# Layout and placement of cached pages, first keys and first scores in an attention decode

## What was changed

A page lies in its slot with one key on each of 128 partitions, where it had two keys on each of 64; the rope rows likewise. A fill has the same bytes, in rows of 1 KB instead of 2 KB. The keys of the first two items, the products with the new keys and the scores of the first item move from `decode` into the last head pair of `attend`. SyncE loads six fills there instead of five, and GpSimd its three pages of four; from fill 4 on ScalarE issues these three pages, two fills per item, between its copies of the transposed probabilities and the next exponential. The page numbers of a fill are read in one group. The rope keys of item n are issued with fill 2n instead of fill 2n+2. GpSimd is left with the queries and six blocks of the output weight.

```diff
-                    sp.dma_start(m.rope_rows[f // 2, 64 * (j % 2):64 * (j % 2) + 64, f % 2, b, j // 2, :],
-                                 io["cache_k_rope"][bass.ds(page, 1)].rearrange("o (p k) c -> p (o k c)", k=2)).then_inc(gathered, 16)
+                    sp.dma_start(m.rope_rows[f // 2, :, f % 2, b, j, :],
+                                 io["cache_k_rope"][bass.ds(page, 1)].rearrange("o p c -> (o p) c")).then_inc(gathered, 16)
...
             stage_free(sp)
-            sp_pages(io, m, sp, 1)
+            sp_pages(nc, io, m, sp, 1)
             scaled(sp)
-            sp_pages(io, m, sp, 2)
+            sp_pages(nc, io, m, sp, 2)
             projected(sp)
-            sp_pages(io, m, sp, 3)
-            sp_pages(io, m, sp, 4)
             sp.wait_ge(gathered, 16 * DEC_BATCH * N_PAGES)
             rope_load(io, m, sp, 0)
+            sp_pages(nc, io, m, sp, 3)
             rope_load(io, m, sp, 1)
+            sp_pages(nc, io, m, sp, 4)
+            sp_pages(nc, io, m, sp, 5)
+            for g in (1, 0):
+                sp.wait_ge(of_ok, seq(PAIRS - 1, g) + 1)
+                o_out(sp, PAIRS - 1, g).then_inc(m.o_last, 16)
...
             stage_free(pool)
-            pool_pages(io, m, pool, 1)
+            pool_pages(nc, io, m, pool, 1)
             store_o(PAIRS - 2, 0)
+            scaled(pool)
+            pool_pages(nc, io, m, pool, 2)
+            projected(pool)
+            pool_pages(nc, io, m, pool, 3)
...
-            last.then_inc(sr_ok, 1)
-            pool.wait_ge(sr_ok, 1)
+            last.then_inc(m.sr_ok, 1)
+            pool.wait_ge(m.sr_ok, 1)
             pool.wait_ge(pj_act, act_count(PAIRS - 1, "ql"))
-            projected(pool)
             queries(nc, m, 0)
-            store_o(PAIRS - 1, 3)
-            scaled(pool)
-            pool_pages(io, m, pool, 2)
-            pool_pages(io, m, pool, 3)
-            store_o(PAIRS - 1, 2)
-            pool_pages(io, m, pool, 4)
-            store_o(PAIRS - 1, 1)
-            store_o(PAIRS - 1, 0)
+            for g in (3, 2):
+                store_o(PAIRS - 1, g)
...
                         project_unit(p + 1, NEXT_AT[n])
+                    if n in NEW_AT and p + 1 == PAIRS:
+                        if n == min(NEW_AT):
+                            pe.wait_ge(m.sr_ok, 1)
+                            pe.wait_ge(pj_act, act_count(PAIRS - 1, "ql"))
+                        new_scores(nc, m, NEW_AT[n])
...
                 transposes(p, NU - 1)
                 if p + 1 < PAIRS:
                     scores(p + 1, 0)
+                else:
+                    cached_scores(nc, m, pe, 0)
                 values(p, 0, 0, 4)
...
                     if not more and n in FIRST_KEYS_AT:
-                        keys_t(nc, dve, m, 0, FIRST_KEYS_AT[n])
+                        keys_t(nc, dve, m, *FIRST_KEYS_AT[n])
...
-LATE_WO = (5, 6, 7)
...
-FIRST_KEYS_AT = {10: (0, 0), 11: (0, 1), 12: (1, 0), 13: (1, 1), 14: "rope"}
 KEY_PARTS = [(0, 0), (0, 1), (1, 0), (1, 1), "rope"]
-
-
-def page_load(io, m, eng, f, some, landed):
-
-    for b, j in some:
-        at = f * 8 + b * 4 + j
-        page = eng.value_load(m.pages[0:1, at:at + 1])
-        rows_, c = slice(64 * (j % 2), 64 * (j % 2) + 64), (b * 2 + j // 2) * 2 * KV_LORA
-        eng.dma_start(m.slot[f % SLOTS][rows_, c:c + 2 * KV_LORA], io["cache_kv_latent"][bass.ds(page, 1)]
-                      .rearrange("o (p k) c -> p (o k c)", k=2)).then_inc(landed, 16)
...
-def pool_pages(io, m, pool, f):
-
-    if f >= 4:
-        pool.wait_ge(m.p_in[f % 4], pool_in(f - 4))
-    page_load(io, m, pool, f, BY_POOL, m.p_in[f % 4])
+NEW_BANK = 3
+NEW_AT = {12: 0, 13: 1, 14: 2, 15: 3}
+FIRST_KEYS_AT = {3 + i: (i // 5, KEY_PARTS[i % 5]) for i in range(10)}
...
+def page_load(nc, io, m, eng, f, some, landed):
+
+    at = f * 8 + some[0][0] * 4 + some[0][1]
+    pages = nc.values_load_multi_w_load_instructions(m.pages[0:1, at:at + len(some)], [eng.engine])[1]
+    for (b, j), page in zip(some, pages):
+        c = (b * 4 + j) * KV_LORA
+        eng.dma_start(m.slot[f % SLOTS][:, c:c + KV_LORA], io["cache_kv_latent"][bass.ds(page, 1)]
+                      .rearrange("o p c -> (o p) c")).then_inc(landed, 16)
...
+def pool_pages(nc, io, m, pool, f):
+
+    page_load(nc, io, m, pool, f, BY_POOL, m.p_in[f % 4])
+
+
+def act_pages(nc, io, m, act, f):
+
+    if f >= 6:
+        act.wait_ge(m.a_in[f % 2], act_in(f - 2))
+    page_load(nc, io, m, act, f, BY_POOL, m.a_in[f % 2])
...
     dve.wait_ge(m.c_in[f % SLOTS], sp_in(f))
-    if b:
+    if b and f < 4:
         dve.wait_ge(m.p_in[f % 4], pool_in(f))
+    elif b:
+        dve.wait_ge(m.a_in[f % 2], act_in(f))
...
+def new_scores(nc, m, q):
+
+    out = m.ps[:, NEW_BANK, 256 + q * N_SAMPLE:256 + (q + 1) * N_SAMPLE]
+    for k in range(KC):
+        nc.tensor.matmul(out, m.qlt[:, k, 2 * q:2 * q + 2, :].rearrange("p b c -> p (b c)"), m.cknew[:, k, :], start=k == 0, stop=False)
+    nc.tensor.matmul(out, m.sr[0:2 * ROPE, q, :, :].rearrange("p b c -> p (b c)"), m.rtnew[:, :], start=False, stop=True).then_inc(m.new_ps, 1)
+
+
+def cached_scores(nc, m, pe, n):
+
+    q = n // STEPS
+    pe.wait_ge(m.qj_ok, q + 1)
+    pe.wait_ge(m.x_ok, 5 * (n + 1))
+    if n >= 2:
+        pe.wait_ge(m.d_ex, n - 1)
+    x = m.xt[n % 2].rearrange("p (j h b c) -> p j h b c", j=KEY_ROWS, h=2, b=2)
+    qj = m.qj[q % 2].rearrange("p (j b c) -> p j b c", j=KEY_ROWS, b=2)
+    for j in range(KEY_ROWS):
+        for b in range(2):
+            for i in range(4):
+                r = slice(32 * i, 32 * i + 32)
+                last = nc.tensor.matmul(m.ps[64 * b:64 * b + 64, i, score_half(n)], qj[r, j, b, :], x[r, j, :, b, :],
+                                        start=j == 0, stop=j == KEY_ROWS - 1)
+    last.then_inc(m.d_sc, 1)
...
-            for i in range(2):
-                sp.wait_ge(m.o_st[i], 16 * 2 * PAIRS)
-            for f in range(5, FILLS):
-                if f == 6:
-                    sp.dma_start(f32(o0[:, 1, :, :]), m.o_blocks[0]).then_inc(o0_in, 16)
+            rope_load(io, m, sp, 2)
+            for f in range(6, FILLS):
                 if f >= SLOTS:
                     sp.wait_ge(pv, f - SLOTS + 1)
-                sp_pages(io, m, sp, f)
-                if f % 2 == 0 and f >= 6:
-                    n = f // 2 - 1
+                sp_pages(nc, io, m, sp, f)
+                if f % 2 == 0:
+                    n = f // 2
                     sp.wait_ge(x_ok, 5 * (n - 1))
                     rope_load(io, m, sp, n)
-            sp.wait_ge(x_ok, 5 * (ITEMS - 2))
-            rope_load(io, m, sp, ITEMS - 1)
+                if f == 10:
+                    for i in range(2):
+                        sp.wait_ge(m.o_st[i], 16 * (2 * PAIRS - 1))
+                    sp.wait_ge(m.o_last, WD_IN + 32)
+                    sp.dma_start(f32(o0[:, 1, :, :]), m.o_blocks[0]).then_inc(o0_in, 16)
...
-            queries(nc, m, 1)
             k = 0
-            for f in range(5, FILLS):
-                if f >= SLOTS:
-                    pool.wait_ge(pv, f - SLOTS + 1)
-                pool_pages(io, m, pool, f)
-                if f >= 9 and f % 4 == 1 and k < LATE_WO[0]:
+            for q in range(1, DPAIRS):
+                if q > 1:
+                    pool.wait_ge(sc, STEPS * (q - 1))
+                    pool.wait_ge(wo_lo, k)
+                queries(nc, m, q)
+                for k in range(k, LATE_WO[0] * q // (DPAIRS - 1)):
                     if k:
                         pool.wait_ge(wo_lo, k)
                     pool.dma_start(wst[:, :], io["w_a_out"][k * P:(k + 1) * P, :]).then_inc(wo_in, 16)
-                if f >= 9 and f % 4 == 2 and k < LATE_WO[0]:
                     pool.wait_ge(wo_in, 16 * (k + 1))
                     nc.gpsimd.tensor_copy(m.wo_hi[:, k, :], wst[:, :]).then_inc(wo_hi, 1)
                     pool.wait_ge(wo_hi, k + 1)
                     nc.gpsimd.tensor_tensor(m.wo_lo[:, k, :], wst[:, :], f32(m.wo_hi[:, k, :]), ALU.subtract).then_inc(wo_lo, 1)
-                    k += 1
-                if f in (15, 23):
-                    q = (f + 1) // 8
-                    pool.wait_ge(sc, STEPS * (q - 1))
-                    pool.wait_ge(wo_lo, k)
-                    queries(nc, m, q)
+                k += 1
...
                 if n + 1 < ITEMS:
-                    scores(n + 1)
-            out_first(0, 3)
+                    cached_scores(nc, m, pe, n + 1)
+            out_first(0, 4)
             values(ITEMS - 1)
-            out_first(3, 6)
+            out_first(4, 7)
             latent_out(DPAIRS - 1)
-            out_first(6, 8)
+            out_first(7, 10)
...
+            act_pages(nc, io, m, act, 4)
+            act_pages(nc, io, m, act, 5)
             exp(0)
             for n in range(ITEMS):
                 probs_t(n)
+                for f in range(2 * n + 6, min(2 * n + 8, FILLS)):
+                    if f >= SLOTS:
+                        act.wait_ge(pv, f - SLOTS + 1)
```

(88 more changed lines are left out.)

## The program it belongs to

```python
def mla_attend_sample(q_nope, q_rope, c_kv, k_r, cache_kv_latent, cache_k_rope, page_table, w_a_uk, w_a_uv):
    past_c = cache_kv_latent[page_table].reshape(b, -1, KV_LORA)      # 32 pages of 128 keys x 256
    past_r = cache_k_rope[page_table].reshape(b, -1, QK_ROPE)         # 128 keys x 32
    q_lat = jnp.einsum('bqhd,chd->bqhc', q_nope, w_a_uk)
    sc_past = (einsum('bqhc,bkc->bhqk', q_lat, past_c) + einsum('bqhd,bkd->bhqk', q_rope, past_r)) * ATTN_SCALE
    sc_new = (einsum('bqhc,bkc->bhqk', q_lat, c_kv) + einsum('bqhd,bkd->bhqk', q_rope, k_r)) * ATTN_SCALE
    sc_new = jnp.where(causal, sc_new, -jnp.inf)
    p = softmax(concatenate([sc_past, sc_new], -1))
    o_lat = einsum('bhqk,bkc->bqhc', p[..., :n_past], past_c) + einsum('bhqk,bkc->bqhc', p[..., n_past:], c_kv)
    return jnp.einsum('bqhc,chd->bqhd', o_lat, w_a_uv)
```

## Where the time went without the edit

| | |
|---|---|
| median of 3 (lowest to highest) | 1579.05 us (1576.88 to 1584.47) |
| profiled execution, its span | 1583.12 us, 1581.4 us |
| busy TensorE / VectorE / ScalarE / GpSimd over the span | 96% / 59% / 35% / 18% |
| `decode`, from its first matmul to the start of `mix` | 491.73 to 701.0 us |

### Profiler output for the unedited kernel

How to read it: one execution, slowest core, us unless ns; L and a number is a source line. 1 busy time by engine, 2 the same in 40 slices (tenths; PEclk the granted TensorE clock), 3 DMA queues, 4 the chain that set the end, 5 groups by cost and what they waited for, 6 DMA issues and landing times. The chain is left out here.

```text
span 1581.4 us, 32270 instructions
## 1 busy us (share of the span) xinstructions
PE 1523.6 (96%) x11757; PEld 1382.7 (87%) x11757; DVE 933.9 (59%) x1723; ACT 551.8 (35%) x1188; POOL 281.4 (18%) x508
## 2 busy tenths in 40 slices
PE   8999999999996888899999999999999999999998
PEld 8988888888885565577899999999999999999996
DVE  5676666666665666537765554455555445555547
ACT  5465665555661222232242212130221213022136
POOL 2011011110144466100011202031120203112000
PEclk9999999999997989899999999999999999999999
DMA  6112111111134888643132012020201202020003
GB/s 230 42 41 55 41 40 37 29 39 37 32 94 135 222 223 223 174 131 110 40 94 68 28 52 66 27 66 13 66 28 52 66 27 66 13 66 29 24 27 121
DMA packets 124097, 117.75 MB, mean 74 GB/s; under 512 B 38879, under 2 KB 98461, under 8 KB 123856
## 3 DMA queue, kind: packets, MB, share of 16 engines
q1 hardware_dynamic: 116256, 94.66, 20.7%
q0 software_dynamic: 7296, 20.40, 4.7%
q10 hardware_dynamic: 432, 1.21, 0.2%
HBM read 106.08 MB, written 14.34 MB: 76 GB/s over the span
## 5 line engine op out<-in xcount | busy, mean ns | idle before, releaser
L2088 PE MATMUL banks<-act_hi,up_hi 128*128 128x352 f32 (+2 forms) x1040 | 335.8, 323 | 0.7 <-PEq L1659 0.7
L2090 PE MATMUL banks<-act_hi,up_lo 128*128 128x352 f32 (+2 forms) x1040 | 335.7, 323 | 0.0
L2089 PE MATMUL banks<-act_lo,up_hi 128*128 128x352 f32 (+2 forms) x1040 | 335.4, 323 | 0.0
L2088 PEld LDWEIGHTS banks<-act_hi,up_hi 128*128 128x128 f32 x1040 | 195.6, 188 | 1.0 <-issue 0.9
L2089 PEld LDWEIGHTS banks<-act_lo,up_hi 128*128 128x128 f32 x1040 | 195.8, 188 | 0.0
L2090 PEld LDWEIGHTS banks<-act_hi,up_lo 128*128 128x128 f32 x1040 | 195.6, 188 | 0.0
L2391 DVE TENSOR_TENSOR o_t<-o_t,banks 128x352 f32<-128x352 f32 x240 | 121.0, 521 | 95.2 <-PE banks L2090 95.0
L2370 DVE SCALAR_TENSOR_TENSOR conv_out<-conv_in,conv_now,conv_out 128x1072 f32<-128x1072 f32 x42 | 64.6, 1539 | 185.4 <-ACT conv_out L2244 185.4
L1103 DVE TENSOR_REDUCE neg_max<-banks 128x1 f32<-128x896 f32 (+7 forms) x128 | 96.7, 756 | 110.4 <-PE banks L875 109.3
L2088 PE MATMUL banks<-gated_hi,down_hi 128*128 128x352 f32 x480 | 156.1, 325 | 0.0
L2089 PE MATMUL banks<-gated_lo,down_hi 128*128 128x352 f32 x480 | 154.5, 322 | 0.0
(11 more groups left out here) (342 smaller groups left out, 3130.3 us busy)
## 6 DMA issues: line engine op xcount, KB each, us to landing
weight_stage<-in_w_f_up SPq DMA_DIRECT2D x44, 512.0 KB, 4.7
page_slot<-in_cache_kv_latent SPq DMA_DIRECT2D x100, 128.0 KB, 4.1
down_stage<-in_w_f_down SPq DMA_DIRECT2D x22, 512.0 KB, 4.2
page_slot<-in_cache_kv_latent POOLq DMA_DIRECT2D x60, 128.0 KB, 4.2
rope_rows<-in_cache_k_rope SPq DMA_DIRECT2D x256, 16.0 KB, 2.0
o_blocks<-o_t POOLq DMA_DIRECT2D x32, 128.0 KB, 2.3
rope_slot<-rope_rows SPq DMA_DIRECT2D x16, 256.0 KB, 5.9
z<-in_x_prompt SPq DMA_DIRECT2D x8, 512.0 KB, 3.5
```

The costliest lines, as they stand in the source:

```text
L2088: nc.tensor.matmul(o, ws[0], xs[0], start=first, stop=False)
L2089: nc.tensor.matmul(o, ws[0], xs[1], start=False, stop=False)
L2090: return nc.tensor.matmul(o, ws[1], xs[0], start=False, stop=last)
```

## Measured

The kernel now needs 2.6% less time.

The changed kernel takes 1539.55 us (median; 1538.91 to 1540.37) against 1579.47 us (1576.88 to 1584.47) before: ratio 0.9744, 95% interval 0.9719 to 0.9768, 40 us less. The profiled executions have spans of 1581.4 and 1538.7 us, 42.7 us apart.

A forecast was written before the change was run, and what follows sets the result against it. The prediction took late rope keys, then transfers at 236 GB/s, to bound the loop, where no engine is full. 18 us there plus 7 us net at the hand-over made 25 us less: 1554 us, range 1538 to 1572.

The forecast's parts named there:

- 18 us in the loop of sixteen items: Cached attention loop: 10.3 us per item on average instead of 11.5, so 15 x 1.2 = 18 us less.
- 7 us at the hand-over: Hand-over to cached attention: first exponential some 12 us earlier, 5 us lost lengthening the last head pair, 7 us net.
- An item is held back by rope keys that come late; what remains is transfers at 236 GB/s, 10.3 us an item.: Loop: VectorE's 22.6 us of rope-key waits go; 2.36 MB at 236 GB/s takes 10.0 us, 10.3 expected per item.
- Rows of 1 KB are as fast as rows of 2 KB.: Page transfers in the loop: packets of 1 KB in place of 2 KB were taken as equally fast.
- ScalarE's issues pass while TensorE makes the next scores.: Loop: six issues on ScalarE, at about 0.9 us, pass while TensorE makes the next scores.
- the contrary case of 7.6 us for six: Loop: issues meet a full queue, smaller packets move slower, 12.6 us an item, hand-over gains nothing: 1595 us; slower 0.07.

## Review

### Why the prediction was right in direction and too small

It forecast 1554 us (25 us less), from 18 us in the loop of sixteen items and 7 us at the hand-over to it. Measured were 1539.55 us, 40 us less: faster, inside the range of 1538 to 1572 by 1.6 us. In the profiled executions the hand-over (up to the first exponential) gave 6.2 us and the loop 36.4. That the time still fell into the range is in part luck. Without the layout, which the sum put at nothing, the rest of the change measured about 18 us (1565.03 us, ratio 0.9885), less than the 25 forecast; and in that rest stands the move of issues off GpSimd, which had no term either.

The main cause is the layout of the cached pages. A page's transfer that writes 128 partitions with 1 KB rows moves faster than one that writes 64: in the same 85 us of the loop 302 GB/s against 253 with everything else kept, at busy shares of the transfer engines of 0.94 and 1.04. With the layout alone put back the kernel took 1565.03 us: 22 us of the 40 are lost (ratio to before 0.9885 instead of 0.9744), and the loop takes 158.8 us instead of 136.2. The layout alone in the old kernel took 1564.70 us, 1.06% or about 17 us less. With rows of 1 KB on 64 partitions the kernel took 1565.80 us and moved 231 GB/s, against 253 for rows of 2 KB there, so the row length is not what helps. The Trainium skill's page "SBUF — State Buffer", section "Door 1: The DMA port swizzle", says that 64 neighbouring partitions reach 8 of the 16 ports into SBUF, and gives 196 GB/s for partitions 0 to 63 against 328 for all 128, measured at 1 MiB. The runs agree in direction, and their own step decides here: it is smaller, 253 to 302 GB/s, in a kernel whose pages of 128 KB go in turn to the lower and the upper half of the partitions.

Step by step:

- *An item is held back by rope keys that come late; what remains is transfers at 236 GB/s, 10.3 us an item.* The diagnosis was half of it, and the size was wrong. 236 GB/s at a share of 0.90 was taken as what transfers reach, but it was what they reached in the old layout. The item became 9.08 us, under the 10.0 us which that rate allows. With the rope keys issued early alone, in the old kernel, the time was 1570.63 us, a gain of about 9 us (ratio 0.9942): VectorE's 44.8 us of waits for rope keys gave way to 36.4 us of waits for pages. With all else of the change kept and the rope keys late again, the loop lost 4.8 us; the kernel took 1546.67 us, a ratio (0.9762) that cannot be told from that of the full change.
- *Rows of 1 KB are as fast as rows of 2 KB.* On 64 partitions they were slower, 231 GB/s against 253, though the kernel took the same time within the noise (1565.80 and 1565.03 us). Above all it was the wrong question: the same edit doubles the partitions that each transfer writes, and there was the largest part of the gain, 22 us in a sum that held nothing for it. This is the step that failed.
- *ScalarE's issues pass while TensorE makes the next scores.* In the loop they did. Six issues in a row took ScalarE 3.6 to 4.7 us, 0.6 to 0.8 each where about 0.9 was taken; the contrary case of 7.6 us for six did not come. For three of the fifteen later items the profile names a transfer as what ended ScalarE's wait for the maximum, but in two of them the maximum had ended only 0.03 us before the exponentials began. In the third it was ready at 555.14 us, ScalarE's issues ended at 555.64, and the exponential began at 555.82. Timeline of the changed kernel:

```profile
552.84 2.80 ACTq L1224 DMA_DIRECT2D head_weights_stage<-in_cache_kv_latent  x3
...
554.98 0.16 DVE L1594 TENSOR_TENSOR neg_run_max<-neg_run_max,neg_new_max 128x1 f32<-128x1 f32 x1
...
555.82 1.11 ACT L1527 ACTIVATE d_probs<-banks,neg_run_max 128x1024 f32<-128x1024 f32 x1 [5.15 <-DMA head_weights_stage<-in_cache_kv_latent]
```

- *What moving three pages of a fill away from GpSimd gives* had no term in the sum. With them back on GpSimd the kernel took 1557.39 us and lost 15 us of the 40 (ratio 0.9840), though the transfers keep their speed: the issues stand behind GpSimd's layout of queries, and three of the fifteen items then take 15.3 to 16.4 us. About 2 us in each of two of these are not the issue: the last step of the maximum took 1.93 and 2.19 us there, where it took 0.16 in most items. The Trainium skill's page "DMA: Bandwidth & Descriptors", section "Issuing engines are not separate DMA queues", says that transfers of all issuers run on the same 16 engines and that another issuer saves only issue time. The trace agrees on the rate (317 and 321 GB/s, worked out to a full share); what was saved here is the time for which GpSimd was busy with other work.
- *The hand-over, 7 us net.* Measured 6.2. Products and scores left the start of the loop; the last head pair's final product with the inverse sums moved from 486.09 to 492.82 us (6.7 us, where 5 were allowed), and from there to the first exponential it took 7.4 us instead of 20.4 (12.9 less, where 12 were forecast). The size was nearly met, although ScalarE's first six page issues, for which the forecast took nothing here, stand ahead of that exponential: its maximum was ready at 496.05 us and it came at 500.25, and with GpSimd issuing the pages it came at 496.02.

The parts do not add up: 22, 15, 3 and 6 us are more than 40, which fits that each of the layout, the issuer and the rope order shortens a wait that the others shorten too. The hand-over was read from the two traces, not undone by itself. Nor was the reading of a fill's page numbers in one group: SyncE's five issues took 4.2 us before, 3.6 with the new layout alone, 3.1 with everything but the layout and 2.4 in the changed kernel, which fits a gain of 1.2 us by the group at either layout. What that is worth in the kernel's time is not shown. Why the step between 64 and 128 partitions is the size it is stays open.

### What to carry to other kernels

A transfer rate read from a profile belongs to the shape of its transfers: before taking GB/s at a high busy share as a ceiling, look at how many partitions one transfer writes. A wait named in the profile is the last to end, not the limit; ask which transfer or engine would be waited for next, and price the change against that. An engine that issues transfers on a deadline should have no long work ahead of them in its queue.

### What the runs showed of the hardware that was not expected

With pages on 64 partitions the transfer engines moved 231 to 253 GB/s at a busy share of 1.04 to 1.05, and with pages on 128 partitions 302 at 0.94: a busy share near 1 does not say that the bytes flow as fast as they can. VectorE's last step of the maximum, 128x1 in size, took 0.16 us in ten of the fifteen later items of the changed kernel. In four items it fell into a subtraction of GpSimd's on the output weight; there it took 1.45, 0.23, 0.50 and 1.07 us, and each time it ended 0.01 to 0.02 us after the subtraction. That it waits for GpSimd is read from these ends and was not tested. And TensorE's mean granted clock was higher in the loop that was fed better. From the first to the sixteenth exponential, windows of before and of after:

```profile
506.46:679.09 172.63, 144.58 (x2770) 102.63 (x2772) 109.77 (x145) 38.75 (x83) 75.53 (x139) 0.92 0.79 207
```
```profile
500.25:636.44 136.19, 133.30 (x2770) 96.58 (x2772) 107.42 (x141) 38.76 (x84) 43.44 (x75) 0.98 0.85 269
```

The same 2770 products kept TensorE busy for 144.58 us at a mean granted clock of 0.92 and for 133.30 us at 0.98. In the old kernel TensorE idled for 28 us in this stretch, in the new one for 3: by the profile's busy time it is now what the loop is nearly full of. How much of the gain came by the clock was not separated from the waits.
